# A hybrid decoder layer on one core: early modulation by row pairs, and four moves of work between engines

## The chip, the cores and the metric

One core of a Trainium2 chip runs the program. The metric is device time in microseconds for one launch. PE is the matrix engine (TensorE), PEld its weight load, DVE the vector engine, ACT the scalar engine, POOL is GpSimd and SP the engine that issues most DMAs. PSUM is the memory that PE writes, in eight banks of 128 x 512 floats; everything else lies in SBUF.

## The reference

x is 1024 tokens by 1024 features. A mixer and a mixture of experts each stand between two norms, with shift, scale and gate from a conditioning vector c. The parts that the change touches:

```
mod = silu(c) @ w_ada + b_ada                        # six vectors of 1024
h = rmsnorm(x, g_pre_mix) * (1 + sc1) + sh1
q, fz, iv, gz, xr, yr = split(h @ w_in)
# HGRN2: S_t = diag(f_t) S_{t-1} + k_t v_t^T, o_t = S_t^T q_t, k = (1-lb) sigmoid(-fz)
hr = rg_lru(causal_dwconv(xr))
o_b = rmsnorm(hr * gelu(yr), rg_norm_g)
x = x + gt1 * rmsnorm(concat(o_a, o_b) @ w_out, g_post_mix)
...
y = hier_moe(h2)     # every token: two experts of 32, weighted sum of their two rows
out = x + gt2 * rmsnorm(y, g_post_ffn)
```

## The kernel before, in words

Each engine runs a program of its own, in the order in which it is written; semaphores join them. There is no planner. For the mixer, `mixer_steps` (L65) writes one list `STEPS`, and every engine walks it and does its part of each step, so the place of a step in the list sets its place in every queue.

**Start.** SP loads parameters, x transposed in two halves (`hT`, `ld_x`), the constants (`ld_con`, with the matrix of ones), four blocks `early[n]` of w_ada (512 columns of all 1024 rows each) and the weights of xr and yr into the two buffers of `ring` (L434 to L442). POOL at once asks for the first of the later blocks of w_ada (L554). ACT squares the tiles of x (L639), PE sums the squares over the partitions with ones (L1427), ACT takes the root (L642), DVE inverts it (L975) and multiplies all eight tiles of hT by it (L977). The shift comes from DVE, which adds up c times the rows of early blocks 0 and 1 (`ada_acc`, L963 and L965), and from PE, which turns the sums into columns (L1434); the scale comes from PE alone: products of c with the rows of blocks 2 and 3 (L1438), a copy by ACT (L658), and columns again (L1444). L980 to L982 finish both (`SH1`, `A1`, semaphore `a1_ready`). Then ACT applies them (L666), rounds h to a high half (L668), and DVE makes the low half (L1008).

**Projections.** A product of two full-precision matrices is three matmuls on high and low halves (`products`, L1448 to L1450). For xr, yr, q and iv the weights are split too: ACT makes the high half (`split_high`, L654), DVE the low one (`split_low`, L1001). q's high halves lie where yr's lay, so all four wait until yr's projections are done (L651). PE writes the groups into three banks in turn; ACT reads them out. Between the groups the list holds the convolution, gates and scan of RG-LRU (`conv`, `gate`, `scan`), the product with gelu (`gelu_mul`, L1048), the RG norm (`norm`: squares by ACT at L744, into two buffers in turn, sums by PE at L1537, root by ACT at L746, reciprocal and scaling by DVE at L1060 and L1062), and the steps `ada` and `row`, in which DVE accumulates a later block of w_ada (L963, L965) and PE sums it (L1544). iv's high halves wait for the scaled output (`ob_ready`).

**Levels.** HGRN2 is computed by doubling: for each head a step `base` and six steps `level`. PE multiplies k and q (L1561), DVE merges the scores into `pbuf` under a mask (L1081, L1096), DVE updates q (L1084, L1104) and the products of f (L1085, L1105), and POOL updates k (L562, L570). The next step of a head waits for both (`updated`, `k_updated`). Between them PE does the projections of f and gz (L1480, whole floats).

**Experts and tail.** A loop over 32 experts follows; its rows go to `y_rows` in memory. Then SP loads for each tile i of 128 tokens its two rows per token (`y_pair`). ACT scales the first (`first_row`, L915), DVE adds the second times its weight (`second_row`, L1407), ACT squares and sums (L927) and takes the root (L928), DVE inverts (L1415), multiplies by the gate (L1416) and adds x1 (L1418), ACT's queue stores the tile (L919).

## Time and profile before

| | us |
|---|---|
| median of 3 runs | 1268.3 (1268.13 to 1268.56) |
| the profiled execution, its own time | 1268.66 |
| its span in the profile | 1266.7 |
| PE busy | 1155.5 (91%) |
| DVE busy | 933.7 (74%) |
| ACT busy | 682.7 (54%) |
| POOL busy | 253.3 (20%) |

All times in the rows are counted from the start of the span. In a timeline a row gives start, duration, engine, line, operation, what it writes and reads, and in brackets the idle time of the engine before it and what ended it. A row of several instructions ("x4") is one stretch. The durations of matmuls in a row overlap, so the distance of starts tells their pace. The granted clock (PEclk) is 1.00 at full level and 0.50 at half.

### The profile page before, as it was taken

The page shows a single profiled execution, that of the slowest core. Times are in us where ns is not written, and L with a number is a line of the kernel's source. Part 1 is how long each engine was busy: PE and PEld are TensorE (multiplying, and loading weights), DVE is VectorE, ACT ScalarE, POOL GpSimd, SP SyncE. Part 2 cuts the span into 40 slices and gives each one's busy share as a digit, 9 for nine tenths or more (in the row PEclk, how much of TensorE's full clock was granted, in tenths as well). Part 3 has the DMA queues.
Part 4 walks back from the last instruction along what each step waited for, and adds up shares of the span by engine and source line. Part 5 has one row for each costly group of instructions (what it writes and reads, how often), then busy time and mean ns, then how long its engine had stood idle before and what let it go on. Part 6 is the DMA issues. An engine that isn't in the chain of part 4 may idle for free.

```text
span 1266.7 us, 14281 instructions
## 1 busy us (share of the span) xinstructions
PE 1155.5 (91%) x5282; PEld 895.5 (71%) x5282; DVE 933.7 (74%) x975; ACT 682.7 (54%) x629; POOL 253.3 (20%) x182
## 2 busy tenths in 40 slices
PE   4899998999889988999879999999999999999940
PEld 1377765764556687788768888888888888888830
DVE  3857766456874366476779888888888889888838
ACT  3565544212110042333458778777877777777835
POOL 0000000011222210000012343234432343234100
PEclk9899998999899998999889999999999999999985
DMA  9703220441120022221489999999999999999637
GB/s 353 244 1 103 96 100 33 138 161 67 34 100 1 1 70 67 84 93 74 176 355 416 401 389 368 381 381 369 379 386 375 368 378 385 391 386 389 236 128 285
DMA packets 53111, 289.56 MB, mean 229 GB/s; under 512 B 11104, under 2 KB 14416, under 8 KB 40656
## 3 DMA queue, kind: packets, MB, share of 16 engines
q1 hardware_dynamic: 37984, 250.19, 51.4%
q0 software_dynamic: 13904, 34.62, 7.5%
q10 hardware_dynamic: 1184, 4.21, 0.8%
q8 instruction: 26, 0.43, 0.1%
q14 instruction: 13, 0.11, 0.0%
HBM read 280.57 MB, written 25.20 MB: 241 GB/s over the span
## 4 chain that ended last, share of the span: by engine, by line
PE 80%; DVE 11%; DMA 4%; ACT 3%; issue 2%; SPq 0%; DVEq 0%; POOL 0%; POOLq 0%; ACTq 0%
PE banks L1448 19%; PE banks L1450 19%; PE banks L1449 19%; PE banks L1480 9%; PE banks L1561 4%; PE banks L1718 2%; DVE buf L965 2%; PE banks L1427 1%; DMA buf<-in_consts 1%; PE banks L1638 1%; DMA buf<-in_w_ada 1%; PE banks L1735 1%; DVE buf L1416 1%; PE banks L1537 1%; DVE buf L977 1%
## 5 line engine op out<-in xcount | busy, mean ns | idle before, releaser
L1244 DVE TENSOR_TENSOR m_lo<-buf,w_hi 128x2048 fp32r<-128x2048 f32 x192 | 433.6, 2286 | 52.2 <-ACT w_hi L825 52.2
L825 ACT ACTIVATE w_hi<-buf 128x2048 fp32r<-128x2048 f32 x192 | 359.7, 1915 | 2.3 <-DMA buf<-in_w 1.3
L1448 PE MATMUL banks<-w_hi,x_hi 128*128 128x512 f32 x504 | 199.4, 396 | 0.2 <-DVE m_lo L1244 0.2
L1450 PE MATMUL banks<-w_hi,x_lo 128*128 128x512 f32 x504 | 197.0, 391 | 0.0
L1449 PE MATMUL banks<-m_lo,x_hi 128*128 128x512 f32 x504 | 196.4, 390 | 0.0
L1480 PE MATMUL banks<-buf,buf 128*128 128x512 f32 x256 | 113.0, 595 | 0.0
L1448 PEld LDWEIGHTS banks<-w_hi,x_hi 128*128 128x128 f32 x504 | 95.1, 189 | 19.7 <-DVE m_lo L1244 0.6
L1450 PEld LDWEIGHTS banks<-w_hi,x_lo 128*128 128x128 f32 x504 | 94.6, 188 | 20.1
L1449 PEld LDWEIGHTS banks<-m_lo,x_hi 128*128 128x128 f32 x504 | 94.7, 188 | 19.0
L1448 PE MATMUL banks<-w_hi,g_hi 128*128 128x512 f32 x256 | 103.8, 406 | 1.9 <-DVE g_lo L1338 1.9
L1450 PE MATMUL banks<-w_hi,g_lo 128*128 128x512 f32 x256 | 101.3, 396 | 0.0
L1449 PE MATMUL banks<-m_lo,g_hi 128*128 128x512 f32 x256 | 101.1, 395 | 0.0
L587 POOL DMA_INDIRECT y_rows<-buf x32 | 93.0, 2907 | 28.2 <-POOL buf L598 28.2
L598 POOL COPY buf<-buf 128x1 int32 (+1 forms) x32 | 26.7, 834 | 330.2 <-ACT buf L837 330.2
L1480 PEld LDWEIGHTS banks<-buf,buf 128*128 128x128 f32 x256 | 48.0, 192 | 55.8 <-issue 55.0
L1450 PE MATMUL banks<-h_hi,ring_lo 128*128 128x512 f32 x192 | 76.2, 397 | 0.0
L554 POOL DMA_DIRECT2D buf<-in_w_ada x13 | 11.7, 902 | 277.7 <-DVE buf L965 277.7
L1561 PEld LDWEIGHTS banks<-buf,buf 128*128 128x128 f32 x448 | 54.8, 201 | 13.6 <-DVE buf L1096 7.9
L1561 PE MATMUL banks<-buf,buf 128*128 128x128 f32 x448 | 56.4, 286 | 7.6 <-DVE buf L1105 7.6
L965 DVE SCALAR_TENSOR_TENSOR buf<-buf 128x256 f32<-128x256 f32 x112 | 60.3, 539 | 4.0
L819 ACT ACTIVATE x_hi<-banks 128x1024 fp32r<-128x1024 f32 x31 | 31.8, 1027 | 50.2 <-PE banks L1718 50.2
L1448 PE MATMUL banks<-wo_hi,s_hi 128*128 128x512 f32 x128 | 51.9, 405 | 5.7 <-DVE s_lo L1151 5.7
(276 smaller groups left out, 1988.4 us busy)
## 6 DMA issues: line engine op xcount, KB each, us to landing
buf<-in_w SPq DMA_DIRECT2D x96, 2048.0 KB, 10.8
buf<-in_w_ada POOLq DMA_DIRECT2D x13, 1024.0 KB, 5.7
buf<-in_w_in SPq DMA_DIRECT2D x6, 2048.0 KB, 10.1
buf<-in_w_ada SPq DMA_DIRECT2D x4, 2048.0 KB, 20.8
buf<-y_rows SPq DMA_DIRECT2D x8, 1024.0 KB, 12.0
buf<-in_x_t SPq DMA_DIRECT2D x2, 2048.0 KB, 13.5
buf<-in_w_out SPq DMA_DIRECT2D x2, 2048.0 KB, 10.3
buf<-in_x SPq DMA_DIRECT2D x8, 512.0 KB, 3.2
```

The lines of the kernel that those rows point to most:

```text
L587: pool.indirect_dma_start(y_rows, bass.IndirectOffsetOnAxis(ap=idx, axis=0), y_sb, None, bounds_check=2 * T - 1, oob_is_err=False).then_in ...
L598: pool.tensor_copy(sidx[:, q:q + 1], tbl[:, bass.ds(b, 1)]).then_inc(sidx_ready, 1)
L819: act.activation(x_hi[:, q, :], ps[:, 6:8, :].rearrange("p a b -> p (a b)"), ACT.Copy).then_inc(xt_ready, 1)
L825: act.activation(w_hi[:, buf, :], m_raw[s][:, r, :], ACT.Copy).then_inc(hi_ready, 1)
L965: ins = dve.scalar_tensor_tensor(dst, src[:, k, :], cs[:, k:k + 1], dst, ALU.mult, ALU.add)
L1244: dve.tensor_tensor(m_lo[s][:, r, :], m_raw[s][:, r, :], as32(w_hi[:, buf, :]), ALU.subtract).then_inc(lo_ready, 1)
L1448: mm(out_, xh, wh, start=first_, stop=False)
L1449: mm(out_, xh, wl, start=False, stop=False)
L1450: return mm(out_, xl, wh, start=False, stop=last_)
L1480: return mm(out_, ring[n % 2][:, k, c], hT[:, k, t], start=k == 0, stop=k == KD - 1)
L1561: ins = mm(out_[:, c * P:(c + 1) * P], kbuf[:, h, c * P:(c + 1) * P], qbuf[:, h, c * P:(c + 1) * P], start=True, stop=True)
L1718: ins = nc.tensor.transpose(o_[:, k * P:(k + 1) * P], every(x_ring[:, q, :], KD, k), ident)
```

## The change

- **Modulation by row pairs.** Early block n now holds rows 2n and 2n+1 of each partition's eight (in the view by k), with all 2048 columns. As a block lands, DVE adds up its 1024 columns of the shift and PE its 1024 columns of the scale. The loads come in another order: constants after the first half of x, xr's weights before the last early block. POOL's first later block waits for the last early one. DVE's eight normalised tiles are spread: four before the last early block, one after, three between the low halves of h, as are three of xr's splits.
- **k updates on DVE**, ahead of those of q in each step.
- **q's split**: parts 0 and 1 get an own buffer and stand during yr's groups 13 and 14; parts 2 and 3 still wait for yr's last group.
- **The norm**: squares go into `gy`, one buffer per tile, after group 19; sums, root, reciprocal and scaling stand after group 20 instead of 19.
- **Tail**: for odd tiles PE sums both rows, multiplied by two diagonal matrices of the weights that ACT makes beforehand; ACT and DVE read these sums from PSUM. Even tiles go as before.

```diff
@@ mixer_steps
-             16: ["conv3"], 17: ["gate3", "mul3"], 19: ["norm"]}
+             16: ["conv3"], 17: ["gate3", "mul3"], 19: ["square"], 20: ["norm"]}
...
+        if n in (13, 14):
+            split("q", n - 13)
         if n == 15:
-            for r in range(4):
-                split("q", r)
+            split("q", 2)
+            split("q", 3)
@@ buffers
-    win_hi["q"] = win_hi["yr"]
+    q_hi = halves("w_q_hi", 176, 4, HALF), win_hi["yr"][:, 4:8, :]
...
-    early = [region3(kb, KD, HALF) for kb in (64, 80, 128, 144)]
+    early = [region3(kb, 2, 2 * D) for kb in (64, 128, 144, 160)]
...
+    wdiag = region(176, NT * P).rearrange("p (j i t) -> p j i t", j=2, i=NT // 2)
...
+    def summed_rows(i):
+
+        return ps[:, i - 1:i + 1, :].rearrange("p a b -> p (a b)") if i % 2 else y_pair[:, i, 0, :]
@@ SP
-            sp.dma_start(con, consts).then_inc(ld_con, 16)
+                if i == 0:
+                    sp.dma_start(con, consts).then_inc(ld_con, 16)
...
-                sp.dma_start(early[n], ada_v[:, :, n * HALF:(n + 1) * HALF]).then_inc(ld_early[n], 16)
...
+                sp.dma_start(early[n], ada_v[:, 2 * n:2 * n + 2, 0:2 * D]).then_inc(ld_early[n], 16)
+                if n == 2:
+                    sp.dma_start(ring[0], first_weights(0)).then_inc(ld_ring[0], 16)
+            sp.dma_start(ring[1], first_weights(1)).then_inc(ld_ring[1], 16)
@@ POOL
+            pool.wait_ge(ld_early[3], 16)
             for u in range(ADA_POOL):
...
-            for n, step in enumerate(LEVEL_ORDER):
...
-                    pool.tensor_tensor(k2, k2, f2[:, :, 1:2].to_broadcast([P, T // 2, 2]), ALU.mult).then_inc(k_updated, 1)
...
-                    pool.tensor_tensor(ke, ke, tm[:, :, 1:2].to_broadcast([P, T // (2 * m), m]), ALU.mult).then_inc(k_updated, 1)
@@ ACT
-                        act.wait_ge(proj_done, GROUPS[("yr", CT - 1, 1)] + 1)
...
+                if name == "q" and r == 2:
+                    act.wait_ge(proj_done, GROUPS[("yr", CT - 1, 1)] + 1)
...
-                act.wait_ge(xs_ready, KD)
+                act.wait_ge(xs_ready, k + 1)
...
-                elif kind == "rg_norm":
-                    act.wait_ge(scan_done, CT)
+                elif kind == "rg_square":
                     for ct in range(CT):
                         act.wait_ge(gmul_done, ct + 1)
-                        if ct >= 2:
-                            act.wait_ge(rgsq_summed, ct - 1)
-                        act.activation((xc, rgate)[ct % 2], rgbuf[:, ct, :], ACT.Square).then_inc(rgsq_ready, 1)
+                        act.activation(gy[:, ct, :], rgbuf[:, ct, :], ACT.Square).then_inc(rgsq_ready, 1)
+                elif kind == "rg_norm":
...
+            def weight_diagonals(n):
+
+                for j in range(2):
+                    ins = act.activation(wdiag[:, j, n, :], ident, ACT.Copy, scale=wtok[:, j, 2 * n + 1:2 * n + 2])
+                ins.then_inc(fin_a, 1)
...
-                if i + 1 < NT:
+                if i % 2 and i + 1 < NT:
                     first_row(i + 1)
-                act.wait_ge(fin_b, i + 1)
-                link(act.activation(junk, y_pair[:, i, 0, :], ACT.Square, accum_out=ssq[:, 2, i:i + 1]))
+                if i % 2:
+                    act.wait_ge(fin_e, i // 2 + 1)
+                else:
+                    act.wait_ge(fin_b, i // 2 + 1)
+                link(act.activation(junk, summed_rows(i), ACT.Square, accum_out=ssq[:, 2, i:i + 1]))
@@ DVE, start
+            early_rows(0)
+            early_rows(1)
             dve.wait_ge(rms_ready, 1)
             link(dve.reciprocal(rbc, rbc))
-            for k in range(KD):
-                dve.tensor_tensor(hT[:, k, :], hT[:, k, :], rbc, ALU.mult).then_inc(xs_ready, 1)
+            early_rows(2)
+            for k in range(4):
+                normed(k)
+            early_rows(3)
+            split_low("xr", 0)
+            normed(4)
             dve.wait_ge(modc_ready, 4)
@@ DVE, levels
+                    dve.tensor_tensor(k2, k2, f2[:, :, 1:2].to_broadcast([P, T // 2, 2]), ALU.mult).then_inc(k_updated, 1)
                     dve.tensor_tensor(q2, q2, f2[:, :, 0:1].to_broadcast([P, T // 2, 2]), ALU.mult)
...
+                    ke = pairs(kbuf[:, h, :], m)[:, :, 0, :]
+                    dve.tensor_tensor(ke, ke, tm[:, :, 1:2].to_broadcast([P, nb, m]), ALU.mult).then_inc(k_updated, 1)
                     dve.tensor_tensor(qo, qo, tm[:, :, 0:1].to_broadcast([P, nb, m]), ALU.mult)
@@ DVE, tail
-                if i + 1 < NT:
+                if i % 2 and i + 1 < NT:
                     second_row(i + 1)
...
-                dve.scalar_tensor_tensor(y, y, rst[:, 2, i:i + 1], gate2, ALU.mult, ALU.mult).then_inc(fin_g, 1)
+                dve.scalar_tensor_tensor(y, summed_rows(i), rst[:, 2, i:i + 1], gate2, ALU.mult, ALU.mult).then_inc(fin_g, 1)
@@ PE, start
+            for n in range(4):
+                pe.wait_ge(ld_early[n], 16)
+                for kk in range(2):
+                    k = 2 * n + kk
+                    for half in range(2):
+                        ins = mm(ps[0:1, 3 + half, :], cs[:, k:k + 1], early[n][:, kk, D + half * HALF:D + (half + 1) * HALF], start=k == 0, stop=k == KD - 1)
+                        if k == KD - 1:
+                            ins.then_inc(erow_mm, 1)
+            pe.wait_ge(acc_ready, 2)
@@ PE, tail
+            for i in range(1, NT, 2):
+                pe.wait_ge(fin_a, i // 2 + 1)
+                pe.wait_ge(ld_y[i], 16)
+                for j in range(2):
+                    for half in range(2):
+                        ins = mm(ps[:, i - 1 + half, :], wdiag[:, j, i // 2, :], y_pair[:, i, j, half * HALF:(half + 1) * HALF],
+                                 start=j == 0, stop=j == 1)
+                ins.then_inc(fin_e, 1)
```

## Rows read from the trace of the kernel before

**Rows 1.** Timeline of PE, the rows behind the idle stretches in question.
```profile
58.01 0.77 PE L1448 MATMUL banks<-h_hi,w_xr_hi 128*128 128x512 f32 x1 [4.84 <-DVE h_lo_a L1008]
...
164.38 0.51 PE L1448 MATMUL banks<-h_hi,w_yr_hi 128*128 128x512 f32 x1 [2.98 <-DVE ring_lo L1001]
...
196.63 3.75 PE L1537 MATMUL banks<-buf,buf 128*128 128x512 f32 x4 [3.94 <-ACT buf L744]
...
330.65 3.75 PE L1561 MATMUL banks<-buf,buf 128*128 128x128 f32 x16 [4.41 <-DVE buf L1105]
...
359.73 3.42 PE L1561 MATMUL banks<-buf,buf 128*128 128x128 f32 x16 [3.19 <-DVE buf L1105]
```

**Rows 2.** Windows: stretch, length, busy time of each engine, PEclk, DMA share, GB/s.
```profile
24.60:35.70 11.10, 11.10 (x30) 5.02 (x28) 10.64 (x15) 5.30 (x6) 0.00 (x0) 1.00 1.05 386
160.00:210.00 50.00, 43.07 (x147) 28.78 (x146) 30.35 (x34) 26.80 (x28) 1.77 (x2) 0.90 0.25 84
320.00:380.00 60.00, 52.40 (x233) 33.94 (x232) 45.76 (x62) 10.48 (x15) 13.83 (x10) 0.91 0.21 71
1232.00:1236.00 4.00, 0.00 (x0) 0.00 (x0) 2.30 (x4) 3.25 (x5) 0.00 (x0) 0.50 1.03 418
```

The engines of such a row are PE, PEld, DVE, ACT and POOL, in this order.

**Rows 3.** Timeline of all engines, the start.
```profile
12.22 2.00 ACT L639 ACTIVATE buf<-buf 128x1024 f32<-128x1024 f32 x2 [7.84 <-DMA buf<-in_x_t]
...
18.55 17.06 PE L1427 MATMUL banks<-buf,buf 128*128 128x512 f32 x32 [18.55 <-DMA buf<-in_consts]
...
36.32 7.03 PE L1438 MATMUL banks<-buf,buf 128*1 128x512 f32 x16
...
44.72 9.17 DVE L977 TENSOR_TENSOR buf<-buf,buf 128x1024 f32<-128x1024 f32 x8
...
51.22 1.94 PE L1444 MATMUL banks<-buf,buf 1*128 1x1 f32 x16
```

**Rows 4.** DMA queues from 0 to 12.2 us: POOL's queue, packets, MB, share.
```profile
q0 software_dynamic: 263, 1.04, 23.2%
```

**Rows 5.** Line 1212, a product from PSUM: shortest, median and longest ns.
```profile
L1212 DVE SCALAR_TENSOR_TENSOR buf<-banks,buf,buf x8: 1283/1284/1285, 522.1 to 618.7; 128x1024 f32<-128x1024 f32 x8
```

**Rows 6.** Timeline of DVE around the end of yr.
```profile
159.59 3.47 DVE L1048 TENSOR_TENSOR buf<-buf,buf 128x1024 f32<-128x1024 f32 x3
163.01 4.63 DVE L1001 TENSOR_TENSOR ring_lo<-buf,w_yr_hi 128x1024 fp32r<-128x1024 f32 x4
```

**Rows 7.** Timelines of DVE and ACT, RG norm to iv.
```profile
207.70 6.55 DVE L1060 RECIPROCAL buf<-buf 128x1024 f32<-128x1024 f32 x1 [7.07 <-ACT buf L746]
214.29 4.88 DVE L1062 SCALAR_TENSOR_TENSOR buf<-buf,buf,buf 128x1024 f32<-128x1024 f32 x4
...
223.89 3.62 DVE L965 SCALAR_TENSOR_TENSOR buf<-buf 128x256 f32<-128x256 f32 x7
...
246.16 0.60 ACT L708 ACTIVATE buf<-banks 128x512 f32<-128x512 f32 x1 [4.84 <-PE banks L1450]
```

**Rows 8.** The chain of waits, the norm's sums: start, duration, what.
```profile
196.63 9.88 PE banks L1537 x16
```

**Rows 9.** Line 1104, q's update in the levels: shortest, median and longest ns.
```profile
L1104 DVE TENSOR_TENSOR buf<-buf,buf x24: 662/1102/1228, 329.5 to 457.1; 128x512 f32<-128x512 f32 x24
```

**Rows 10.** Timeline of DVE ahead of the wait at 330.
```profile
322.97 5.53 DVE L965 SCALAR_TENSOR_TENSOR buf<-buf 128x256 f32<-128x256 f32 x7
```

**Rows 11.** Timelines of ACT and DVE, the tail.
```profile
1232.67 1.15 ACT L915 ACTIVATE buf<-buf,buf 128x1024 f32<-128x1024 f32 x1 [1.72 <-DMA buf<-y_rows]
...
1239.26 1.28 DVE L1416 SCALAR_TENSOR_TENSOR buf<-buf,buf 128x1024 f32<-128x1024 f32 x1
...
1243.11 1.28 DVE L1416 SCALAR_TENSOR_TENSOR buf<-buf,buf 128x1024 f32<-128x1024 f32 x1
...
1258.50 1.28 DVE L1416 SCALAR_TENSOR_TENSOR buf<-buf,buf 128x1024 f32<-128x1024 f32 x1
...
1261.15 1.28 DVE L1416 SCALAR_TENSOR_TENSOR buf<-buf,buf 128x1024 f32<-128x1024 f32 x1
```

More of the change, by code:

```diff
@@ L100, in mixer_steps @@
                 steps.append(("gelu_mul", int(item[3])))
+            elif item == "square":
+                steps.append(("rg_square",))
             else:
@@ L190, in build, with high_part @@
     win_hi = {n: halves(f"w_{n}_hi", kb, KD, HALF) for n, kb in (("xr", 80), ("yr", 144), ("iv", 112))}
-    win_hi["q"] = win_hi["yr"]
+    q_hi = halves("w_q_hi", 176, 4, HALF), win_hi["yr"][:, 4:8, :]
+    def high_part(name, k, n=1):
+        part, k = (q_hi[k // 4], k % 4) if name == "q" else (win_hi[name], k)
+        return part[:, k:k + n, :]
     ring_lo = halves("ring_lo", 0, 2 * KD, HALF)
@@ L356, in build @@
     ld_y = [sem(f"ld_y{i}") for i in range(NT)]
-    fin_a, fin_b, fin_s, fin_g, fin_o = (sem(n) for n in "fin_a fin_b fin_s fin_g fin_o".split())
+    fin_a, fin_b, fin_e, fin_s, fin_g, fin_o = (sem(n) for n in "fin_a fin_b fin_e fin_s fin_g fin_o".split())
     o_sent = sem("o_sent")
@@ L631, in _ @@
             act.wait_ge(ld_par, 16)
-            act.activation(cs, PR("c"), ACT.Silu).then_inc(cs_ready, 1)
+            act.activation(cs, PR("c"), ACT.Silu).then_inc(small_out, 1)
             act.wait_ge(exp_in, 1)
-            act.activation(tiny[:, 0:3, :], tiny[:, 0:3, :], ACT.Exp).then_inc(exp_out, 1)
+            act.activation(tiny[:, 0:3, :], tiny[:, 0:3, :], ACT.Exp).then_inc(small_out, 1)
             for k in range(KD):
@@ L813, in soft_exp @@
                 act.wait_ge(exp_in, 2)
-                act.activation(soft, soft, ACT.Exp).then_inc(exp_out, 1)
+                act.activation(soft, soft, ACT.Exp).then_inc(small_out, 1)
             def x_out(b, q):
@@ L1082, in _ @@
                                         v3(ps[:, bank:bank + 2, :].rearrange("p a b -> p (a b)"))).then_inc(merged, 1)
-                    q2, f2 = (b[:, h, :].rearrange("p (b two) -> p b two", two=2) for b in (qbuf, fbuf))
+                    k2, q2, f2 = (b[:, h, :].rearrange("p (b two) -> p b two", two=2) for b in (kbuf, qbuf, fbuf))
+                    dve.tensor_tensor(k2, k2, f2[:, :, 1:2].to_broadcast([P, T // 2, 2]), ALU.mult).then_inc(k_updated, 1)
                     dve.tensor_tensor(q2, q2, f2[:, :, 0:1].to_broadcast([P, T // 2, 2]), ALU.mult)
@@ L1403, in second_row @@
             def second_row(i):
-                dve.wait_ge(fin_a, i + 1)
+                dve.wait_ge(fin_a, NT // 2 + i // 2 + 1)
                 dve.wait_ge(ld_y[i], 16)
@@ L1536, in _ @@
                         for half in range(2):
-                            ins = mm(ps[:, 4 + half, :], ones, (xc, rgate)[ct % 2][:, half * HALF:(half + 1) * HALF], start=ct == 0, stop=ct == CT - 1)
+                            ins = mm(ps[:, 4 + half, :], ones, gy[:, ct, half * HALF:(half + 1) * HALF], start=ct == 0, stop=ct == CT - 1)
                         ins.then_inc(rgsq_summed, 1)
```

100 lines of the change are left out of this document (51 added, 49 removed).

## The prediction

> **What bounds it now.** I read the idle times of TensorE (PE) first, since outside the start and the tail it has work nearly all the time. [Rows 1] are the five idle stretches that the change touches, each with what ended it: the first projection at 58.0 waits for a vector-engine (DVE) result, q for its low halves (2.98 us), the RG norm for squares (3.94), two level steps for DVE (4.41 and 3.19). Then the windows [rows 2]: after such stretches the granted clock is at its half level (1.2 of 2.4 GHz) for a while, seen as means of 0.90 and 0.91. Time lost is length times what is missing: 5.0 us in 160 to 210 and 5.4 in 320 to 380, part of it over idle time. Before 58 a chain of loads and DVE work sets the pace, and behind 1230 DVE alone. The expert loop between (about 655 to 1215) is untouched.
>
> Durations are from the profiled execution, 1268.66 us (span 1266.7 and 2.0 around it). The median is 1268.3, so the sum goes from 1268.66 and 0.36 comes off at the end.
>
> **The start.** Today the sums of squares wait until 18.55 for the constants, which follow both halves of x_t, though the first half is there at 12.22 [rows 3]. The new order puts the constants behind the first half. POOL's first w_ada load, which moved 1.04 MB in that time [rows 4], now waits for the last early block; at 386 GB/s [rows 2] this is 2.7 us. So x_t's first half lands at 9.5, the constants at 10.3, and the sums begin at 10.6, behind one square of 1.0. At 17.06 us as today [rows 3] they end at 27.7 (35.6 today). Root and reciprocal took from 35.6 to 44.7; this makes 36.8. DVE adds two early rows (1.28 each, the form of [rows 5]) and four normalised tiles (9.17/8 each): 44.0.
>
> The last early block now lies behind x_t, three blocks and xr's weights: 12.9 MB behind the first half. At 386 GB/s it lands at 42.9. If its longer runs move at the 418 GB/s of the 4 KB rows of the tail [rows 2], it is 40.6. I take 41.7. The Trainium skill (DMA: Bandwidth & Descriptors, Specifications) gives 512 B as enough for line rate; by that the 2 KB runs would not be slower, and the sum would have 42.9. The two rows differ by 8%, but not at one place of the program.
>
> PE has the row products of three blocks done at 27.7 + 24 x 0.44 = 38.3 (16 passes take 7.03, [rows 3]) and waits 3.4 us; the last eight then take 3.5 at full and 7.0 at half clock: 45.2 to 48.7, I take 47. DVE's column sums are ready at 44.0 + 2.6 = 46.6, just ahead. The small products behind (1.94 and about half of that, [rows 3]) and hand-offs make 3.9: the modulation is ready at 50.9, where today DVE's tiles end at 53.9 and it is there at about 54.2. That is 3.3 sooner. Moved behind it on DVE are three normalised tiles, 9.17/8 each, which with the splits now crowd the low halves of h that PE's first triple waits for; most fits into DVE's waits for ScalarE (ACT), and I charge half of one, 0.6. **Gain 2.7**, bounds 0.3 (both half clock and 386) and 4.3. The later POOL load is first used beyond 100: free. SP issues the same loads otherwise.
>
> **q's split.** PE waits 2.98 us and resumes when DVE has done three products (3.47) and the first of four low halves (4.63) [rows 6]. The first two high halves move up during yr, so ACT is out of the way, but DVE is not: two products and the first low half still take until 159.59 + 3 x 1.16 = 163.1. PE resumes 1.2 sooner, then lacks the second low half (165.4) for 0.8. The other parts wait for yr's end as all did; behind that wait on ACT stands only q's own reading. The idle time is then short, and I return 1.7 of the 5.0 us of half clock. **Gain 2.1**, bounds 1.2 and 3.0.
>
> **The norm.** The squares get own buffers, and the sums come one projection group later. A group is 5.44 (4.84 + 0.60, [rows 7]), which covers the squares. Gone are 3.94 idle, and 16 passes take 7.0 instead of 9.88 [rows 8]: 6.8. **What is late next** is iv. Its low halves need the reciprocal (6.55), the scaling (4.88) [rows 7] and their high halves. With group 19 ending at 192.7 as now, the sums end at 205.0 and the scaling at 217.6; two low halves follow to 222.8, then DVE's ada accumulation (0.35 + 3.62, [rows 7]) stands before the third: 228.0. PE comes to iv at 205.0 + 3 x 5.44 + 0.6 = 221.9, seven us earlier than now, and wants the third 2.7 later. It waits 3.3 us, with perhaps 1.7 of half clock behind it. **Gain 3.0**: 6.8 less 3.3 and 0.5; bounds 1.8 and 6.8.
>
> **k updates on DVE.** POOL's 28 products go; DVE gets them. The price is bounded by the same shape for q, 0.66 to 1.23 [rows 9], and POOL explains that spread: beside it, seven accumulations took 5.53 us [rows 10] that take 3.62 alone [rows 7]. Without POOL I take 0.66. Ahead of the 4.41 wait DVE wins 1.9 and pays 0.66: 1.25 sooner. Ahead of the 3.19 wait the seven take 5.0, so about 0.9. Both waits stay, shorter. Of 5.4 us of half clock I return 2.1, as the second wait comes to 2.3. Elsewhere gz's projections cover the 24 x 0.66 + 4 x 1.15 = 20.4 us; without that cover they would be on the path. POOL's later work, the stores of h2, finds the queue free sooner. **Gain 4.3**, bounds -1.3 (no relief: two updates at 0.66) and 6.5.
>
> **The tail.** DVE's period is 3.84 (1239.26 to 1243.11), of which a second row takes 1.2, as 2.65 in the last tile shows (1258.50 to 1261.15) [rows 11]. Odd tiles lose it. But tile 1 now needs four products on PE, eight passes: 6.9 us at the half clock of that stretch (0.50, [rows 2]), 3.5 at full; PE was soon at full clock in the start, so 5.2 to 6.9 from its landing at 1232.67 [rows 11]. ACT's square and root add 1.6: DVE takes up tile 1 at 1240.4 rather than 1239.1. From there seven tiles of 2.65 and two second rows make 21.0: 1261.3, against 1263.7 (1261.15 and its two steps). Reading PSUM costs nothing: the same form takes 1.28 from banks [rows 5] and 1.28 here. The eight diagonals of ACT lie in its wait for the first rows; its stores stay behind the next square as now. **Gain 2.4**, bounds -0.5 and 3.8.
>
> **Sum:** 2.7 + 2.1 + 3.0 + 4.3 + 2.4 = 14.5. From 1268.66 that is 1254.2, as a median 1253.8; I say 1254.
>
> **Rivals.**
> 1. *No new wait at iv.* For it: DVE's order may slip in PE's favour, if the early parts gain less. Against: the ada step is written between the second and third split. 3.8 us more: 1250. Chance 0.15.
> 2. *Half clock in PE's new places*: row products and tail at two passes' price. Tile 7 lands near 1251 (six loads and three stores behind tile 1 at 418 GB/s), and with all odd tiles at 6.9 PE ends at 1260, so the tail is 0.5 slower; the start keeps 0.8. For it: idle time ahead of both [rows 1, 2]. 9.7 in all: 1258.6. Chance 0.17.
> 3. *It doesn't do what it says*: DVE is no sooner, so each wait is replaced by one as long. All lower bounds, 0.3 + 1.2 + 1.8 - 1.3 - 0.5 = 1.5: 1266.8, within the noise. Chance 0.05.
> 4. *DVE becomes the bound of the levels* (slower). It is busy for 45.8 of 60 us there [rows 2]; about ten updates come on top, 7.1 us at the low price and 13.4 at the high one (one of them is twice as wide). From 14.2 on it is full, and PE then waits at every step. If all 20.4 us lie on the path and the other gains (10.2) stand, it is 1278.5. Against: POOL, the cause of 1.23, is gone. The Trainium skill (Perfetto Trace Analysis, Optimizing Scalar/DVE Operations) lets a full DVE give work to GpSimd, the reverse of this edit, but doubts it where both share a port. [Rows 10] show DVE slowed beside POOL. Chance 0.03.
>
> **How the numbers follow.** The forecast has 0.60. All bounds together give 1244 and 1267, but five terms seldom miss the same way: 1247 to 1262 holds the forecast, rivals 1 and 2, and leaves out 3 and 4 and the ends. A change of 0.2% (2.5 us) is about what a measurement of this kernel can tell from none. Faster by more: 0.60 + 0.15 + 0.17 = 0.92; same 0.05; slower 0.03.
>
> **What would show it.** Right: sums of squares from about 10.6, first projection near 55; less than 2.5 us idle at q; no idle before the norm's sums, but about 3 in the first iv group, ended by a low half; DVE's seven accumulations at 3.6 everywhere; waits of about 3 and 2 in the levels; a DVE period of about 6.5 for two tiles in the tail. Wrong: constants landing later than 12, more DVE waits in the levels, PE's odd tiles later than DVE wants them, or a longer expert loop.

## The result, and the profile after

Ten runs of the changed kernel have a median of 1262.54 us (1256.21 to 1265.54), ten of the kernel before 1269.01: a ratio of 0.9946, 95% interval 0.9933 to 0.9958. In two later sets on other chips it stood at 0.9933 and 0.9944. So it won 6.5 to 8.5 us, where 14.5 were forecast: the direction was right, the size was about half, and the first median lies half a us above the range. Of the runs further down, one of 3322.89 us (the kernel with k on POOL and filled waits) is left out as an outlier.

The profiled run took 1264.86 us with a span of 1263.0. Its PE timeline, the rows that answer to [rows 1]:

```profile
54.80 0.77 PE L1498 MATMUL banks<-h_hi,w_xr_hi 128*128 128x512 f32 x1 [4.24 <-DVE h_lo_a L1049]
...
161.75 0.47 PE L1498 MATMUL banks<-h_hi,w_q_hi 128*128 128x512 f32 x1 [1.75 <-DVE ring_lo L1001]
...
163.93 0.50 PE L1498 MATMUL banks<-h_hi,w_q_hi 128*128 128x512 f32 x1 [0.55 <-DVE ring_lo L1001]
...
224.88 0.50 PE L1498 MATMUL banks<-w_iv_hi,h_hi 128*128 128x512 f32 x1 [3.21 <-DVE ring_lo L1001]
...
324.31 2.87 PE L1611 MATMUL banks<-buf,buf 128*128 128x128 f32 x16 [3.09 <-DVE buf L1150]
...
351.98 3.20 PE L1611 MATMUL banks<-buf,buf 128*128 128x128 f32 x16 [2.38 <-DVE buf L1150]
```

Every wait of the mixer came out about as forecast: first projection 54.8, 2.3 us of idle time at q, none ahead of the norm's sums, a new wait of 3.2 at iv, 3.1 and 2.4 in the levels. What did not come is the clock. The windows (columns as in [rows 2]):

```profile
107.00:115.00 8.00, 6.16 (x17) 4.19 (x17) 2.95 (x4) 1.89 (x3) 0.93 (x1) 0.79 0.98 354
...
160.00:210.00 50.00, 47.71 (x186) 34.03 (x186) 33.47 (x34) 23.88 (x26) 1.77 (x2) 1.00 0.25 84
222.00:232.00 10.00, 7.12 (x23) 4.73 (x24) 5.65 (x10) 1.00 (x3) 0.88 (x1) 0.83 0.73 268
320.00:380.00 60.00, 54.52 (x247) 34.73 (x247) 45.07 (x71) 8.63 (x13) 0.00 (x0) 0.94 0.21 71
```

160 to 210 has the full clock back, but the new wait at iv has brought half clock with it (0.83 in 222 to 232), 320 to 380 has risen only from 0.91 to 0.94, and 107 to 115, a wait of 1.84 us that the change doesn't touch, is at 0.79. In the kernel before, the same wait was followed by full clock:

```profile
107.00:115.00 8.00, 6.16 (x27) 4.72 (x26) 5.70 (x10) 2.86 (x4) 0.93 (x1) 1.00 0.83 289
```

DVE around the wait at iv: the accumulation of 0.35 + 3.61 us stands between the second and third low half, as written. Beside no POOL it takes 3.6, not 5.5 [rows 10].

```profile
218.56 1.23 DVE L1001 TENSOR_TENSOR ring_lo<-buf,w_iv_hi 128x1024 fp32r<-128x1024 f32 x1 [1.63 <-ACT w_iv_hi L655]
219.70 0.35 DVE L972 TENSOR_SCALAR buf<-buf 128x256 f32<-128x256 f32 x1
220.08 3.61 DVE L974 SCALAR_TENSOR_TENSOR buf<-buf 128x256 f32<-128x256 f32 x7
223.61 2.35 DVE L1001 TENSOR_TENSOR ring_lo<-buf,w_iv_hi 128x1024 fp32r<-128x1024 f32 x2
```

k's update in the levels, shortest, median, longest; before, q's of the same shape spread from 662 to 1228 [rows 9]:

```profile
L1148 DVE TENSOR_TENSOR buf<-buf,buf x24: 665/684/726, 322.6 to 450.2; 128x512 f32<-128x512 f32 x24
```

The tail, PE and DVE: the products of tiles 1 and 3 (x16) take 9.96 us (7.03 at full clock in a later run), and DVE takes tile 1 up, which here means that it multiplies it by the gate, at 1239.12: 17.3 us after SP issued the first load (1221.85). Before, it was 14.4 after (1224.87 to 1239.26, [rows 11]). From there the period for two tiles is the 6.5 us that was forecast (1239.12 to 1245.62). PE began when tile 1's rows had landed, 9.0 us after the issue; the forecast had 7.8 from the one profile of before.

```profile
1230.89 9.96 PE L1887 MATMUL banks<-buf,buf 128*128 128x512 f32 x16 [14.55 <-DMA buf<-y_rows]
...
1238.92 0.16 DVE L1460 RECIPROCAL buf<-buf 128x1 f32<-128x1 f32 x1 [2.70 <-ACT buf L937]
1239.12 1.28 DVE L1461 SCALAR_TENSOR_TENSOR buf<-banks,buf 128x1024 f32<-128x1024 f32 x1
...
1245.62 1.28 DVE L1461 SCALAR_TENSOR_TENSOR buf<-banks,buf 128x1024 f32<-128x1024 f32 x1
```

### The profile page after: what moved, and what is told of

Its sections match the earlier page's. It is cut to its first block, busy times and chain, and to the rows that moved or that the text cites. A ratio compares the mean times of both kernels' runs of the same rounds, so it can differ in the third digit from the quotient of the medians.

```text
span 1263.0 us, 14305 instructions
## 1 busy us (share of the span) xinstructions
PE 1180.4 (93%) x5314; PEld 906.1 (72%) x5314; DVE 926.9 (73%) x991; ACT 680.5 (54%) x633; POOL 214.7 (17%) x154
## 4 chain that ended last, share of the span: by engine, by line
PE 80%; DVE 10%; DMA 4%; ACT 2%; issue 2%; SPq 1%; DVEq 0%; POOL 0%; POOLq 0%; ACTq 0%
PE banks L1498 19%; PE banks L1500 19%; PE banks L1499 19%; PE banks L1530 9%; PE banks L1611 4%; DMA buf<-in_w_ada 3%; PE banks L1768 2%; DVE buf L974 2%; PE banks L1688 1%; PE banks L1785 1%; PE banks L1580 1%; DVE buf L1461 1%; PE banks L1521 1%; DMA buf<-y_rows 1%; DVE ring_lo L1186 1%
## 5 line engine op out<-in xcount | busy, mean ns | idle before, releaser
L576 POOL DMA_DIRECT2D h_rows<-buf x8 | 4.3, 539 | 328.7 <-DVE buf L1273 328.7
```

## The experiments

A ratio below is against runs of the kernel before on the same chip, with its 95% interval. Theory: each part shortens its wait as forecast, and half clock behind short waits, which comes in one execution and stays away in the next, takes back what the forecast counted as returned. Rival: single parts are worth less than thought.

**A table by stage** is read from the profiles of all kernels, those whose unused products were badly placed included. It cuts each timeline at five starts on PE (gate products 0, 1 and 3; level steps 0 and 10, counted in the order of the list), the first product of the experts, the issue of the y loads, and the end of the span. us per stage:

| kernel | to gate 0 | gate 1 | gate 3 | level 0 | level 10 | experts | y loads | end |
|---|---|---|---|---|---|---|---|---|
| part touched | start | none | q | norm | k on DVE | none | none | tail |
| before | 81.90 | 32.87 | 62.81 | 133.60 | 59.30 | 273.64 | 580.77 | 41.83 |
| start alone | 78.97 | 32.87 | 61.23 | 133.58 | 59.29 | 273.57 | 580.83 | 41.67 |
| norm alone | 81.93 | 32.83 | 62.81 | 131.91 | 57.06 | 273.78 | 580.91 | 42.46 |
| k on DVE alone | 80.83 | 34.24 | 61.35 | 133.45 | 58.00 | 272.10 | 583.53 | 43.50 |
| tail alone | 81.43 | 34.05 | 61.57 | 133.51 | 59.27 | 273.62 | 580.80 | 40.75 |
| q alone | 81.59 | 34.07 | 61.18 | 133.70 | 59.40 | 273.57 | 580.79 | 43.40 |
| changed, first | 78.95 | 34.14 | 61.14 | 131.92 | 56.83 | 275.44 | 583.45 | 41.15 |
| changed, second | 79.07 | 32.83 | 61.06 | 131.97 | 56.68 | 274.08 | 580.64 | 40.78 |
| changed, third | 79.51 | 34.41 | 60.82 | 131.96 | 56.63 | 273.89 | 580.73 | 41.06 |
| changed, k on POOL | 78.58 | 32.86 | 61.07 | 131.94 | 59.76 | 274.02 | 580.67 | 41.19 |
| ada step late | 78.85 | 32.83 | 60.82 | 126.87 | 54.87 | 275.40 | 580.51 | 41.05 |
| busy waits | 79.99 | 32.83 | 60.91 | 130.36 | 54.99 | 272.99 | 580.64 | 40.49 |
| filled, k on POOL | 78.31 | 32.83 | 60.82 | 130.37 | 55.65 | 275.27 | 580.59 | 40.56 |
| filled, k on DVE | 78.95 | 32.86 | 60.84 | 130.36 | 53.52 | 277.26 | 583.47 | 40.44 |
| three steps late | 79.40 | 32.83 | 60.81 | 126.87 | 49.51 | 272.59 | 580.81 | 41.08 |
| same, k on POOL | 78.42 | 32.84 | 60.88 | 126.89 | 48.96 | 272.60 | 580.77 | 41.24 |
| half clock in the tail, first try | 79.45 | 34.41 | 60.75 | 132.02 | 56.61 | 273.85 | 580.71 | 40.81 |
| the tail again | 78.55 | 32.83 | 60.89 | 131.95 | 56.61 | 273.87 | 580.68 | 40.61 |
| k on POOL, with busy waits | 79.02 | 32.86 | 60.95 | 130.36 | 60.00 | 276.56 | 583.48 | 40.47 |
| all short waits busy | 81.34 | 32.86 | 61.43 | 126.87 | 49.52 | 272.16 | 581.45 | 39.17 |

The stages that no part touches are either 32.8 to 32.9 or 34.1 to 34.4, either 580.5 to 580.9 or 583.5 (581.45 in the last row, which has unused products there), and 272.1 to 277.3. Which kernel gets which has no order in it, and that alone moves a run by several us. In the first two of these stages the long value is half clock as well. The yr wait lies in the stage of gate 1, and its six long values are those with half clock behind that wait. All four profiles with 583.5 have a stretch of half clock some 12 us before the y loads, which none of the others has. The changed kernel at this place, in the first profile (long) and in the second (short):

```profile
1207.00:1216.00 9.00, 7.09 (x25) 5.57 (x24) 0.69 (x1) 1.15 (x2) 1.17 (x2) 0.81 0.07 29
...
1201.50:1210.50 9.00, 7.08 (x33) 5.59 (x31) 1.34 (x2) 1.51 (x2) 1.17 (x2) 1.00 0.07 29
```

**The five parts, one at a time.** Each is the kernel before with that part's lines of the diff and no others.

Start alone (row pairs, order of the loads, spread tiles):

```diff
-    early = [region3(kb, KD, HALF) for kb in (64, 80, 128, 144)]
+    early = [region3(kb, 2, 2 * D) for kb in (64, 128, 144, 160)]
```

> The kernel before with the start's part alone. Theory A (the parts give what the waits promise, and spells of half clock behind idle times of 2 to 3 us, which fall differently from run to run, take the rest): first projection near 55.0 instead of 58.0, and a gain of 2 to 3.3 us at the end of the run, with a scatter of some 3 us. Theory B (the sooner start is given back at yr, where the changed kernel had a stall of 1.84 us with a half-clock stretch from 110.3 to 113.7 behind it): that stretch is there again and the gain at the end is 1.4 us or less.

0.9987 (0.9977 to 0.9996), 1.6 us; the first projection starts at 54.87. The number lies between the two theories and decides nothing, as its interval (0.5 to 2.9 us) holds both. In the one profile the half clock of 110 was absent and the start's 2.9 us were not given back, which speaks against the rival. The profile also holds the wait at q untouched by the edit, 2.98 us as before, yet with full clock behind it:

```profile
161.45 0.47 PE L1486 MATMUL banks<-h_hi,w_yr_hi 128*128 128x512 f32 x1 [2.98 <-DVE ring_lo L992]
```

```profile
160.00:176.00 16.00, 14.55 (x57) 10.45 (x58) 11.82 (x15) 6.95 (x9) 0.00 (x0) 1.00 0.36 128
```

The kernel before in the same window:

```profile
160.00:176.00 16.00, 13.02 (x51) 10.34 (x50) 12.22 (x11) 6.26 (x7) 0.00 (x0) 0.89 0.37 131
```

Norm alone:

```diff
-             16: ["conv3"], 17: ["gate3", "mul3"], 19: ["norm"]}
+             16: ["conv3"], 17: ["gate3", "mul3"], 19: ["square"], 20: ["norm"]}
```

> The kernel before with the norm's part alone. Theory A: no wait ahead of the sums, 6.8 us gained at iv's first group, then a wait of about 3.2 us ended by a low half of iv's weights and a half-clock stretch behind it: 1.8 to 2.2 us gained at the end. Theory B (the stretch behind that wait was a chance of the one profiled run): 3 to 3.7 us gained.

0.9988 (0.9977 to 0.9999), 1.5 us; its stage falls by 1.7, and the wait at iv is there (3.23 us) with half clock behind it. That is the first theory, a little under its number; the 3 us of the second lie just outside the interval (0.1 to 2.9 us).

k on DVE alone:

```diff
-                    pool.tensor_tensor(ke, ke, tm[:, :, 1:2].to_broadcast([P, T // (2 * m), m]), ALU.mult).then_inc(k_updated, 1)
+                    dve.tensor_tensor(ke, ke, tm[:, :, 1:2].to_broadcast([P, nb, m]), ALU.mult).then_inc(k_updated, 1)
```

> The kernel before with k's updates on DVE alone. Theory A (both waits become shorter, but each keeps its half-clock stretch): waits near 3.1 and 2.4 us, 1.6 to 2.3 us gained at the end. Theory B (with less idle time the half clock is given back too, as forecast): 3.5 to 4.5 us. Theory C (DVE's 20 us of updates cost something elsewhere in the levels): 1 us or less, and a new idle time of PE between 325 and 460.

0.9998 (0.9989 to 1.0007), 0.3 us: by the number the third theory, but the waits are 3.09 and 2.38 as forecast and there is no new idle time in the levels. Its profile lost elsewhere: 2.8 us between experts and y loads, with the half clock named above, and 1.7 in the tail, where tile 0's rows landed 6.6 us after the issue (4.9 before).

Tail alone:

```diff
+            for i in range(1, NT, 2):
+                pe.wait_ge(fin_a, i // 2 + 1)
+                pe.wait_ge(ld_y[i], 16)
```

> The kernel before with the tail's part alone. Theory A (tile 1's sum is late, because PE is at half clock until its rows are there, and this takes back most): 0.3 to 1.0 us gained. Theory B (the changed kernel's tail was only late because its first rows landed 6.4 us after their load was issued instead of 4.9, which is that run's transfer and not the edit): rows land after about 5 us as before and 2 to 2.5 us are gained.

0.9987 (0.9978 to 0.9997), 1.7 us, between the two. Tile 1's rows reach PE 7.8 us after the issue, and DVE takes the tile up 15.0 after, but then waits 1.7 us for tile 7, whose sum takes 5.90 us on PE.

q alone:

```diff
+        if n in (13, 14):
+            split("q", n - 13)
```

> The kernel before with q's split alone. Theory A: the 2.98 us of idle time at q fall to about 1.8 and 0.6 us, and the half-clock stretch behind them may come or stay away: 1.2 us gained where it comes, 2.4 to 2.9 where it stays away. Theory B (the shorter idle time always keeps the full clock): 2.4 us or more in the median.

0.9989 (0.9980 to 0.9998), 1.4 us by the interval's middle. The waits are 1.76 and 0.57 us. In the profiles without this part, two of five show half clock behind q's wait (62.81 in the table), three none (61.2 to 61.6). Beside those three the stage wins only 0.3 us with the part (61.38 to 61.05 in the mean), and that is the sure part of it.

**The wait at iv.**

```diff
-        if n in (6, 8, 10, 12, 17, 19, 22):
+        if n in (6, 8, 10, 12, 17, 19):
             ada_step()
...
         if n >= 20:
             split("iv", n - 20)
+        if n == 23:
+            ada_step()
```

> The changed kernel with one accumulation of DVE (the ada step between the second and third split of iv's weights) moved behind the fourth split. Theory A (that step alone makes the wait at iv and what follows): the 3.2 us of idle time in iv's first group and the half-clock stretch behind go, and it ends 3 to 5 us before the changed kernel on the same chip. Theory B (another chain, ScalarE's high halves or the scaling, is as late): 1 us or less, and the wait stays, ended by something else.

0.9894 (0.9878 to 0.9910), 1254.65 us beside 1260.08 of the changed kernel on that chip: 5.4 us, a little more than expected (its stage: 5.1). The low halves now follow each other, and PE does not wait:

```profile
216.84 1.23 DVE L1003 TENSOR_TENSOR ring_lo<-buf,w_iv_hi 128x1024 fp32r<-128x1024 f32 x1 [1.63 <-ACT w_iv_hi L657]
218.27 1.23 DVE L1003 TENSOR_TENSOR ring_lo<-buf,w_iv_hi 128x1024 fp32r<-128x1024 f32 x1 [0.21 <-ACT w_iv_hi L657]
219.70 1.23 DVE L1003 TENSOR_TENSOR ring_lo<-buf,w_iv_hi 128x1024 fp32r<-128x1024 f32 x1 [0.21 <-ACT w_iv_hi L657]
220.85 0.35 DVE L974 TENSOR_SCALAR buf<-buf 128x256 f32<-128x256 f32 x1
```

The stage has 126.87 against 133.6 before: 6.7 us, the whole gain of the norm's part (6.8 in the forecast), of which the changed kernel kept 1.6.

**Half clock in the tail, first try.** Eleven products whose result nobody uses:

```diff
+            for n in range(11):
+                mm(ps[:, 6, :], ident, gate2[:, 0:HALF], start=True, stop=True)
             for i in range(1, NT, 2):
```

> The changed kernel with 11 products on PE whose result nobody uses, between the last expert and the tail's first odd tile, so that PE does not stand idle there. Theory A (tile 1 is late since PE starts it at half clock): tile 1's four products take 3.5 instead of 5.8 us, DVE takes it up 2 us sooner, and the run ends 1.5 to 2.2 us before the changed kernel on the same chip. Theory B (the rows' landing sets the tail): 0.5 us or less.

0.9951 (0.9933 to 0.9968), no gain. They were too many:

```profile
1217.19 12.32 PE L1883 MATMUL banks<-buf 128*128 128x512 f32 x22 [4.92 <-issue]
1229.35 7.03 PE L1889 MATMUL banks<-buf,buf 128*128 128x512 f32 x16
```

Tiles 1 and 3 now take 7.03 instead of 9.96, but start 11.6 us after the issue (1217.79), and DVE takes tile 1 up 16.9 after it. It decides nothing about the cost.

**The changed kernel again**, no edit.

> The changed kernel once more, as the mate of the other runs on this chip and for a second profile. Theory A (half-clock stretches fall differently in each run): the stretches at 110, 493, 506 and 1209 us of the first profile are partly gone and others are there; each one that is gone shows as about 1.7 us, and spans and mean granted clocks of the runs lie on one line. Theory B (the edit itself makes these stretches): the same places as in the first profile.

0.9933 (0.9920 to 0.9945). The half clock at 110 and 1209 is gone, that at iv and in the levels stays; its span is 5.9 us shorter. Across the ten first runs the fastest had 0.968 mean granted clock (1256.21 us) and the slowest 0.960 (1265.54). Theory A, except that the stretches at iv, in the levels and at 493 came in both profiles.

**k's updates back on POOL** in the changed kernel:

```diff
-                    dve.tensor_tensor(ke, ke, tm[:, :, 1:2].to_broadcast([P, nb, m]), ALU.mult).then_inc(k_updated, 1)
+                    pool.tensor_tensor(ke, ke, tm[:, :, 1:2].to_broadcast([P, T // (2 * m), m]), ALU.mult).then_inc(k_updated, 1)
```

> The changed kernel with k's updates back on POOL, all else kept. The changed kernel stood at 0.9933 and 0.9946 of before on two chips. Theory A (in its stage the part wins 2.2 to 2.6 us, as the profiles show, and what it lost alone was chance): 0.996 of before, 2.5 us above the changed kernel. Theory B (what it wins in the levels is given back behind them, as its 0.25 us alone say): within 1 us of the changed kernel, 0.993 to 0.995.

0.9935 (0.9923 to 0.9948): by the number, theory B. Its stage, though, is 3 us longer than in the changed kernel (59.76 against 56.7), with waits of 4.41 and 3.20. The two readings contradict each other, and the next runs pursue it.

**The tail again**, with 7 and 4 unused products (ahead of tile 1, behind its wait for ACT's diagonals, and ahead of tile 7):

```diff
+                for n in range({1: 7, 7: 4}.get(i, 0)):
+                    mm(ps[:, 6, :], ident, gate2[:, 0:HALF], start=True, stop=True)
                 pe.wait_ge(ld_y[i], 16)
```

> The changed kernel with products on PE that nobody uses, now fitted to the idle time: 7 before tile 1's rows are there (11 ended 3 us behind them) and 4 before tile 7's. Theory A (half clock in the tail costs): tile 1's four products take 3.5 us instead of about 5.5, DVE takes tile 1 up 13.5 to 14.5 us behind the issue of the loads instead of 15 to 17, no wait for tile 7, and the tail from that issue to the end takes 39 to 39.7 instead of 40.8 to 41.2 us: 0.9925 to 0.9935 of before. Theory B (the rows' landing alone sets it): 40.8 us or more and no change.

0.9924 (0.9904 to 0.9943), which is theory A's number to 0.0001, but the tail takes 40.6 us, which is nearer to theory B's 40.8 than to A's 39.7, so the number has it from other stages. Tile 1 was late once more (taken up 16.7 us after the issue), as its rows landed only 9.8 after it and the wait for the diagonals put the seven too far back, and only tile 7 shows the effect:

```profile
1226.78 7.31 PE L1889 MATMUL banks<-buf,buf 128*128 128x512 f32 x16
...
1239.05 3.60 PE L1885 MATMUL banks<-buf 128*128 128x512 f32 x8
1244.12 3.70 PE L1889 MATMUL banks<-buf,buf 128*128 128x512 f32 x8 [1.47 <-DMA buf<-y_rows]
```

Without them, in the second profile of the changed kernel, tile 7 takes 5.77 and DVE waits for it:

```profile
1244.00 5.77 PE L1887 MATMUL banks<-buf,buf 128*128 128x512 f32 x8 [5.24 <-DMA buf<-y_rows]
...
1251.27 0.16 DVE L1460 RECIPROCAL buf<-buf 128x1 f32<-128x1 f32 x1 [1.57 <-ACT buf L937]
```

**Busy waits.** Unused products in four places of the changed kernel's mixer; at yr, q and iv they stand ahead of the wait for low halves, in the levels ahead of that for `updated`:

```diff
+            FILL = {("yr", 4): (2, 4), ("q", 0): (2, 4 * (CT - 1)), ("iv", 4): (3, 4 * CT)}
...
+                                for _ in range(n_fill):
+                                    mm(ps[:, 7, :], ident, con[:, 0:HALF], start=True, stop=True)
...
+                        n_fill = {4: 3, 9: 2}.get(n, 0)
```

> The changed kernel with 12 products on PE that nobody uses, in the short waits at yr (2), q (2), iv (3) and in the levels (3 and 2), so that PE does not stand idle there. Theory A (the half-clock stretches behind these waits are what ate the gain): the stretches at 110, 226, 325 and 352 us are gone, each worth 1.6 to 1.7 us where it occurred, and the run is 4 to 6 us faster than the changed kernel, 0.9895 to 0.9915 of before. Theory B (they are not caused by the idle time): the stretches stay, and the run is as the changed kernel or 1 us slower.

0.9884 (0.9869 to 0.9898), 1254.67 us: 6 to 8 us faster than the changed kernel (0.9884 against 0.9933 and 0.9946) with 12 products more and no work less. That is more than the 4 to 6 expected. The windows:

```profile
160.00:210.00 50.00, 49.36 (x190) 34.60 (x189) 33.50 (x34) 23.38 (x26) 1.77 (x2) 1.00 0.25 84
222.00:232.00 10.00, 9.36 (x37) 6.16 (x36) 5.77 (x11) 0.90 (x2) 0.88 (x1) 1.00 0.68 249
310.00:360.00 50.00, 47.40 (x212) 28.36 (x211) 38.85 (x61) 10.48 (x15) 0.00 (x0) 1.00 0.25 85
```

All at 1.00. The stage of iv loses 1.6 us (131.95 to 130.36), that of the levels 1.7. With the 1.2 to 1.6 at yr, where it occurs, the stages account for 3.3 to 4.9 of the 6 to 8 us; the rest lies in stages that these products do not touch.

**Three accumulations moved.** On top of the late ada step, two more in the levels:

```diff
-            if half:
+            if half and h < 2:
                 ada_step()
             if h >= 2:
                 steps += lower[:2 + half]
                 lower = lower[2 + half:]
+                if half:
+                    ada_step()
```

> The changed kernel with three of DVE's accumulations moved: the one ahead of iv's third low half (as in the earlier run, 0.9894 of before) and two in the levels, each behind the three steps that it stood ahead of. Theory A (the waits of 3.1 and 2.4 us in the levels stand behind these accumulations alone): both waits fall under 0.5 us, their half-clock stretches go, and the run is 6 to 8 us faster than with the first move alone: 0.983 to 0.985 of before. Theory B (DVE, with k's updates, is too full to be in time without them as well): waits of 1 us or more stay or new ones come behind, and it is within 3 us of the first move alone.

0.9846 (0.9829 to 0.9864), 1251.12 us: 18 us under before. The two waits have 1.11 and 0.38 us, with full clock behind them:

```profile
315.36 2.02 PE L1615 MATMUL banks<-buf,buf 128*128 128x128 f32 x16 [1.11 <-DVE buf L1154]
...
339.36 2.02 PE L1615 MATMUL banks<-buf,buf 128*128 128x128 f32 x16 [0.38 <-issue]
```

Beside the first move alone it is 0.9846 to 0.9894, 6 us; the first wait kept somewhat more than expected.

**k on POOL, with busy waits** (the update lines go back, the unused products stay):

> The kernel with busy waits (0.9884 of before) with k's updates back on POOL; PE's unused products stay in the same waits. Without half clock behind them, the two level waits alone tell the parts apart. Theory A (the part is worth the 1.3 and 0.8 us by which it shortens them): 0.990 to 0.9905 of before, 2.1 us above the kernel with busy waits. Theory B (it gives them back elsewhere): 0.988 to 0.989.

0.9934 (0.9921 to 0.9947), as slow as without busy waits; neither theory. The products stand behind the wait for the merged scores, which DVE delivers later beside POOL: PE was idle 3.52 and 2.42 us, and then the 2.6 and 1.7 us of products came on top. It tells nothing of the part.

**k on POOL, with the three accumulations moved:**

> The kernel with three accumulations moved (0.9846 of before) with k's updates back on POOL. Theory A (with the accumulations out of the way the level waits are gone on either engine, and where k is updated decides nothing): within 1 us of 0.9846. Theory B (DVE beside POOL is slower, 1.1 to 1.2 us for an update instead of 0.7): waits of 0.5 to 2 us come back in the levels and the run is 2 us or more slower, 0.986 or above.

0.9826 (0.9810 to 0.9841). DVE beside POOL is slower, as supposed, and still no wait comes back (0.67 and 0.27 us):

```profile
L1165 DVE TENSOR_TENSOR buf<-buf,buf x24: 676/1100/1223, 312.7 to 434.6; 128x512 f32<-128x512 f32 x24
```

This is theory A, though the kernel is 2.5 us faster than the one with k on DVE, where A allowed 1; the two intervals (some 2 us either way each) still overlap. Once the accumulations stand behind, it makes no difference which engine updates k.

**All short waits busy**, on top of three accumulations moved:

```diff
+                for n in range({1: 6, 7: 4}.get(i, 0)):
+                    mm(ps[:, 6, :], ident, gate2[:, 0:HALF], start=True, stop=True)
```

> The kernel with three accumulations moved, with unused products on PE in the short waits that are left (row products 2, first projection 4, yr 2, q 2, the two first output products 3 and 3, the last down product 2) and in the tail 6 ahead of tile 1 (issued 3 us sooner than in the run with 7) and 4 ahead of tile 7. Theory A (half clock behind short waits is what is left of the scatter and of the lost gain): the stretches behind these waits are gone, 4 to 8 us faster than without them, 0.978 to 0.981 of before, and a scatter of under 3 us. Theory B (the stretches move to the next wait): within 2 us of 0.9846.

0.9799 (0.9787 to 0.9812), 1244.19 us, the fastest kernel of the study, 25 us under before; its five runs lie within 4.4 us of each other, not within 3. The gain over three steps late (0.9846) is 6 us, within theory A. Not all of it was well placed: its first gate products start 2 us later (81.34), and the six ahead of tile 1 end too early, so that tile 1 is at half clock again. Even so it shows what tile 7 costs: tile 1 is taken up 15.2 us after the issue, tile 7's sum takes 3.67, DVE does not wait for it, and the tail takes 39.2 us. In the kernels without unused products in the tail whose tile 1 was as early, DVE waited 1.6 to 1.7 us for tile 7, and the tail took 40.4 to 41.1.

```profile
1232.72 3.67 PE L1911 MATMUL banks<-buf,buf 128*128 128x512 f32 x8 [2.07 <-DMA buf<-y_rows]
```

**The changed kernel a third time:**

> The changed kernel a third time, as the mate of these runs on this chip. From the two other chips 0.993 to 0.995 of before is expected, 1259.5 to 1262.5 us, with waits of 3.2 us at iv and of 3.1 and 2.4 us in the levels, as in both profiles so far.

0.9944 (0.9929 to 0.9960), with the same waits.

**k on POOL against DVE, waits filled to fit.** The unused products now stand ahead of the wait for the merged scores, 5 and 3 of them with k on POOL, 3 and 2 with k on DVE:

```diff
+                    n_fill = {4: 3, 9: 2}.get(n, 0)
...
                     if free:
                         pe.wait_ge(merged, free)
```

> The kernel with busy waits, k's updates on POOL, and PE's unused products in the levels ahead of the wait for the merged scores, 5 and 3 of them. Theory A (the part is worth what it shortens the two waits by, 1.3 and 0.8 us): 2 us above its mate with the updates on DVE, in which the products are 3 and 2. Theory B (the part gives this back elsewhere): within 0.7 us of the mate.

> The mate: the kernel with busy waits as before (k's updates on DVE), with PE's unused products in the levels moved ahead of the wait for the merged scores, 3 and 2 of them. Both theories: PE idle for under 1 us in the two level waits, no half-clock stretch behind them, and 0.987 to 0.990 of before, like the first kernel with busy waits (0.9884).

0.9925 (0.9904 to 0.9946) with k on POOL, 0.9881 (0.9867 to 0.9895) on DVE. First POOL, then DVE:

```profile
317.23 4.46 PE L1623 MATMUL banks<-buf 128*128 128x512 f32 x10
321.82 2.02 PE L1634 MATMUL banks<-buf,buf 128*128 128x128 f32 x16
```

```profile
317.92 2.74 PE L1611 MATMUL banks<-buf 128*128 128x512 f32 x6
321.19 2.02 PE L1622 MATMUL banks<-buf,buf 128*128 128x128 f32 x16 [0.53 <-DVE buf L1150]
```

The level stage takes 55.65 and 53.52 us: 2.13 apart, theory A to a tenth. The whole runs differ by more (5.6 us, with an interval of some 3 either way), of which the rest lies in other stages.

## Why the prediction missed

One error runs through four of the five terms: **the price of half clock behind short waits.** It was counted as returned where a wait became shorter (q, levels), and charged too low where a new one arose (the wait at iv, PE's sums in the tail). The one profile of before showed half clock behind the waits at q and in the levels, and the forecast took a share of it as the price of each lost us of waiting. But the same wait, of the same length, has it in some executions and not in others (1.84 us at yr: in 6 of the 15 profiles without busy waits there, in none of the five with them; 2.98 at q: in 2 of 5), and in the levels a wait of 2.4 or 3.1 us has it as often (13 of 14) as one of 3.2 or 4.4 (11 of 12). The Trainium skill (TensorE: Matmul & The Clock Gate, The HAM clock gate) says that the number of slow matmuls at the start of one and the same kernel changes from run to run; the traces show the like in the middle of a kernel.

By part, the mean of the table's profiles without it (before and the four other parts alone) less the mean of those with it (itself alone and the changed kernel's three). Profiles of one group differ by up to 2.3 us in a stage, so these means are rough:

- **Start**: 81.54 - 79.13 = 2.4, forecast 2.7. The steps hold: sums from 10.68, modulation at 51.0, first projection 54.80 (forecast "near 55"). PE ran the last row products partly at half clock, 5.29 us between the bounds of 3.5 and 7.0. The last row pair had landed at 40.74, close to the 40.6 that the forecast had by the rate of the tail's rows (redone, that sum comes to 40.4 to 40.9). From 20 to 30 us the loads ran at 414 GB/s, mostly in 8 KB rows, and before at 387 in 2 KB rows. The Trainium skill's rule (DMA: Bandwidth & Descriptors, Specifications) had given 42.9; this run does not bear it out.
- **q's split**: 61.95 - 61.05 = 0.9, forecast 2.1. The idle time went a little better than forecast, 2.98 to 1.75 + 0.55, for 0.7 net where 0.4 was forecast. The failing step is "I return 1.7 of the 5.0 us of half clock": three of five profiles had none to return.
- **Norm**: 133.57 - 131.94 = 1.6, forecast 3.0, under the lower bound of 1.8. The 6.8 are there (6.7), and the wait at iv is there (3.2 for 3.3). The failing step is its half clock, charged at 0.5 of a "perhaps 1.7": busy waits, with the wait kept, give 1.6 back, and all seven profiles with this wait show half clock behind it.
- **Levels**: 58.86 - 57.04 = 1.8, forecast 4.3. Two profiles stray (norm alone, 57.06, has full clock behind the second wait; k alone, 58.00, as much half clock as before); without them it is 59.3 - 56.7 = 2.6, still well short. The waits shortened by 1.32 and 0.81 us (forecast 1.25 and 0.9; 2.13 with the waits filled), and k's updates cost 0.68 us each where 0.66 was forecast. The failing step is the returned 2.1: filling the waits wins 3.65 us with k on POOL if one starts from the kernel before (59.3 to 55.65), 4.1 if from the changed kernel with k on POOL (59.76), and 3.2 on DVE (56.7 to 53.5), so only 0.5 to 0.9 had been returned.
- **Tail**: 42.57 - 40.94 = 1.6, forecast 2.4. The period is as forecast. The failing step is "PE was soon at full clock", and it failed at tile 7, for which the sum charged nothing: without unused products ahead of it, its sum took 5.6 to 6.3 us instead of 3.67 in each profile. Where DVE took tile 1 up 14.8 to 15.5 us after the issue (forecast 15.5), it waited 1.6 to 1.7 us for tile 7. In the other profiles without unused products in the tail tile 1 was late itself (17.2 to 17.4), which hides tile 7: its rows had landed 8.6 to 9.0 us after the issue instead of 7.8, and its sum took 6.5 to 6.7, inside the 5.2 to 6.9 of the forecast. That tile 7's price is half clock was shown by filling; for tile 1 three tries were mis-sized, so its price was only read from profiles. The landing, 7.3 to 9.8 us over all profiles, is a second term that one profile had fixed too narrowly. The prediction had named odd tiles that come later than DVE wants them as what would make it wrong.

These sum to 8.3 against 14.5 (9.1 with the levels at 2.6). The three measurements give 6.5 to 8.5, and the five parts alone, by their runs, sum to 6.5.

Of the **rivals**, the first (no wait at iv) did not occur; made by hand it gave 5.4 us (5.1 in its stage), more than the 3.8 it was priced at, for the half clock again. The second held for the tail in part; the row products were partly at half clock without being late. The third is excluded, as each mechanism shows in the profile. The fourth is excluded: PE got no new waits in the levels, and its idle time there, up to step 10, fell from 7.60 to 5.48 us. The Trainium skill's reading that was weighed there (Perfetto Trace Analysis, Optimizing Scalar/DVE Operations), that offloading to GpSimd is doubtful where a port is shared, agrees with the numbers: 0.68 us for an update alone, 1.10 in the median beside POOL; but with the accumulations out of the way this slowness lies under cover.

What stays open: why k on DVE alone measured 0.3 us, and k back on POOL in the changed kernel nothing, when its stage wins 2 us. In the one profile of k on DVE alone, half clock at yr and before the y loads and later rows in the tail make up for it; whether that is chance over its eleven runs was not settled. How much of tile 1's lateness in the tail is half clock and how much the landing of its rows stays open too.

## What to carry to other kernels

When a wait becomes shorter, count its length alone; count the clock behind it as returned only if the wait is gone or the matrix engine is kept busy through it, and charge a new wait with it. One profile cannot tell which short waits cost the clock, so compare the same stage in several. Before moving work to a faster engine, look at what stands ahead of the late instruction in its own queue: moving three accumulations by a few steps won 11 to 13 us on top of the change (0.9846 against 0.9933 to 0.9946), and made one of the five edits needless.

## What the runs showed of the hardware

An idle time of PE as short as 1.84 us was followed by half clock in 6 of 15 profiles, at a cost of 1.2 to 1.6 us, and by full clock in the others; idle times of 2.4 to 4.4 us in the levels were followed by it in 24 of 26. Products that nobody uses kept the full clock through such waits: with 12 of them the kernel was 6 to 8 us faster, of which the stages that they touch show 3.3 to 4.9. Early blocks of w_ada in rows of 2 KB loaded at 387 GB/s, in rows of 8 KB mostly at 414. An update of 128x512 on DVE took 0.68 us alone and 1.10 in the median beside POOL.
